# Hybrid decoder step on eight cores: the first transfers, the splitting of x and the first products in smaller pieces and another order

## The chip, the cores and the metric

The kernel runs on the 8 cores of one Trainium2 chip. Each core works on its own slice and no core waits for another. The metric is device time in microseconds (us) of the slowest core, as the median of several runs.

## What is computed

One layer of a decoder trunk for a prompt of 1024 tokens and 8 sample tokens: a half feed-forward block, a mixing block of two kinds of attention with gates, and a second half feed-forward block. The part that the change touches is the entry of the first one:

```python
def rmsnorm(x, g):
    y = xf * lax.rsqrt(jnp.mean(jnp.square(xf), axis=-1, keepdims=True) + EPS)
    return (y * g.astype(jnp.float32)).astype(x.dtype)

def half_ffn(x, pre_g, post_g, w_gate, w_up, w_down):
    h = rmsnorm(x, pre_g)
    u = jax.nn.silu(h @ w_gate) * (h @ w_up)
    return x + 0.5 * rmsnorm(u @ w_down, post_g)
```

D is 1024, the hidden width 2816, all in float32.

## The kernel before

Each core holds 1024 token columns (its own 128 and those ahead of them that it needs), with the model dimension as KD = 8 tiles of 128 rows. x comes in four **quarters** of 256 columns (`xq[0]` to `xq[3]`, 1 MB each), the weights in **chunks** of 128 x 1024 (512 KB), numbered in the order in which products first use them. Chunks 0 and 1 are gate and up columns of f = 0, chunks 2 and 3 those of f = 1. There is a ring of RING = 3 slots, for raw chunks and for split ones.

float32 accuracy is had from three reduced products. A number is split into a high part (a Copy on ACT, L613 for weights, L727 for x) and a low part (a subtraction on DVE, L619 and L732), and each product adds high x high, high x low and low x high (L654 to L656). So a product over 512 columns ("half") is 8 x 3 = 24 matmuls.

RMSNorm is folded in two. DVE multiplies x by the gain (L709, eight instructions of 256 columns to a quarter) ahead of the split. The factor of each column is found beside it: ACT squares x (L713), POOL adds the eight tiles as a tree of 4, 2 and 1 (L720, L723), PE sums over the partitions with a matmul of ones (step `pre_sum`, L2075), ACT takes the root (L698), DVE the reciprocal (L704). It is applied to the products: `gate_scale` on DVE (L1859) writes gate times factor, ACT does Silu (L1638), POOL multiplies by the factor once more (L1527), DVE multiplies with the up product (`u_f`, L1878), and ACT and DVE split the result (L1644, L1881).

The order of all work is a list written out by `schedule()`. Every engine walks through the same list and does its part of each step, in order, so a step that is late on one engine holds up all that is behind it on that engine. Steps that make a product get a PSUM bank in turn, out of 8 (`plan()`). PE waits in `pe_ready` until the chunk's low part is done and until the bank's last user has been emptied. `("ahead", step)` makes PE do a product at that place of the list while the other engines handle it at its own. `splits_at()` sets where ACT and DVE split each chunk: the first three at places given by hand, the later ones by the last use of the slot that they need.

In the order of before, PE does gate1(0,0), pre_sum 0 and 1, up1(0,0), gate1(0,1), pre_sum 2 and 3, up1(0,1), and then gate1(1,0), up1(1,0), gate1(1,1); the numbers are f and half. The transfers are issued at the start: x quarters 0, 2 and 3 on ACT's queue, chunk 0, x quarter 1, and chunks 1 and 2 on SP's queue, the gains on POOL's.

Of the kernel before, what the change touches and what calls it, by code (L numbers as in the profile page):

```python
# [22 lines left out]
P = 128  # L23
D = 1024
KD = D // P
# [9 lines left out]
HALF, QUART = NT // 2, NT // 4  # L35
# [18 lines left out]
RING = 3  # L54
# [327 lines left out]
def splits_at():  # L382
# [8 lines left out]
    at, place = {("pre_high", 0): [0], ("pre_square", 0): [1], ("pre_square", 2): [2]}, 0  # L391
# [15 lines left out]
def build(nc, A):  # L407
    ctx = ExitStack()
    with ctx:
# [185 lines left out]
        const_in, x_in = S("const_in"), [S(f"x_in{n}") for n in range(4)]  # L595
# [6 lines left out]
        def act_split(act, step):  # L602
            for n in SPLITS[step]:
# [11 lines left out]
        def dve_split(dve, step):  # L615
            for n in SPLITS[step]:
# [24 lines left out]
        def weights(step, width, off, c=0):  # L641
# [3 lines left out]
            return view(hi_of[slot]), view(lo_of[slot])  # L645

# [59 lines left out]
        def dve_pre_scale(dve, q):  # L706
            dve.wait_ge(x_in[q], 16)
            for k in range(KD):
# [6 lines left out]
        def pool_pre_squares(pool, q):  # L715

            pool.wait_ge(squares, q + 1)
# [7 lines left out]
        def act_high(act, q):  # L725
            act.wait_ge(pre_scaled, q + 1)
            act.activation(h[:, :, 0, quarter(q)], h_f[:, :, 1, quarter(q)], ACT.Copy).then_inc(h_hi_done, 1)  # L727

        def dve_pre_low(dve, q):
# [1560 lines left out]
```

## Time and profile before

| | |
|---|---|
| median of 3 runs | 1408.63 us (1408.2 to 1413.87) |
| the profiled execution | 1416.25 us |
| its span, on core 4, the slowest | 1414.4 us |
| spans of the eight cores | 1395.6 to 1414.4 us |
| PE busy | 1304.5 us, 92% of the span |
| DVE, ACT, POOL busy | 51%, 34%, 17% |

PE is TensorE, DVE VectorE, ACT ScalarE, POOL GpSimd, SP the engine that only issues transfers. Times in the rows are counted from the start of the span. "Idle before" is the time in which the engine had nothing to run, with what released it. PEclk is TensorE's granted clock as a share of 2.4 GHz. Matmul durations overlap, so the pitch between starts tells their rate.

### The profile page before, as it was taken

Reading aid. Unit: us, or ns where it says so; the run is one execution under the profiler, and the core shown is the slowest. Engines: PE = TensorE matmul, PEld = TensorE weight load, DVE = VectorE, ACT = ScalarE, POOL = GpSimd, SP = SyncE. Lnnn points to the kernel's source line nnn. Section 1 sums busy time; section 2 is a strip of 40 time slices with the busy share of each in tenths; the row PEclk is TensorE's granted clock in tenths of the full one; section 3 lists DMA queues with packets and bytes.
Section 4 is the critical chain, followed back from the end, with each engine's and each line's share of the span. In section 5 each row is a group of like instructions: output and inputs, shape, how many; then the busy total and the mean of one; then the engine's idle time right before and its main releaser. Section 6 shows DMA issues by size and latency. Waiting matters only on the chain. (4 is left out here: it accounts for less than half of the span.)

```text
span 1414.4 us, 17322 instructions; the slowest of 8 cores (1395.6 to 1414.4 us)
## 1 busy us (share of the span) xinstructions
PE 1304.5 (92%) x6790; PEld 1106.3 (78%) x6790; DVE 715.7 (51%) x1077; ACT 481.3 (34%) x843; POOL 238.7 (17%) x242
## 2 busy tenths in 40 slices
PE   2999999999999999999998678999997998978997
PEld 1788777778888888888886567688987786878997
DVE  6634343434252534344478755545443555467874
ACT  3521111111111111211156454433333333466773
POOL 3510110101101111101005551000003431130100
PEclk9999999999999999999999799899998766588999
DMA  6211133333311513111221322212035543455882
GB/s 193 60 50 51 55 69 62 72 62 68 72 57 34 134 35 116 46 44 60 70 95 52 128 60 85 83 47 68 21 110 171 162 148 126 153 191 173 287 265 81
DMA packets 45388, 138.40 MB, mean 98 GB/s; under 512 B 10075, under 2 KB 13837, under 8 KB 44211
## 3 DMA queue, kind: packets, MB, share of 16 engines
q1 hardware_dynamic: 31280, 110.12, 23.9%
q0 software_dynamic: 9184, 20.06, 7.2%
q10 hardware_dynamic: 4844, 7.12, 2.0%
q8 instruction: 55, 0.90, 0.3%
q14 instruction: 25, 0.20, 0.0%
HBM read 130.17 MB, written 9.75 MB: 99 GB/s over the span
## 5 line engine op out<-in xcount | busy, mean ns | idle before, releaser
L654 PE MATMUL ps<-h,w_hi 128*128 128x512 f32 (+3 forms) x864 | 342.5, 396 | 33.7 <-DVE h L732 24.4
L655 PE MATMUL ps<-h,w_hi 128*128 128x512 f32 (+3 forms) x864 | 340.1, 394 | 0.0
L656 PE MATMUL ps<-h,w_lo 128*128 128x512 f32 (+3 forms) x864 | 338.2, 391 | 0.0
L619 DVE TENSOR_TENSOR w_lo<-w_raw,w_hi 128x1024 fp32r<-128x1024 f32 (+1 forms) x209 | 267.0, 1283 | 123.6 <-ACT w_hi L613 122.0
L613 ACT ACTIVATE w_hi<-w_raw 128x1024 fp32r<-128x1024 f32 (+1 forms) x209 | 215.6, 1041 | 197.6 <-PE ps L656 161.1
L654 PEld LDWEIGHTS ps<-h,w_hi 128*128 128x128 f32 x864 | 165.2, 191 | 72.5 <-issue 26.3
L656 PEld LDWEIGHTS ps<-h,w_lo 128*128 128x128 f32 x864 | 164.9, 191 | 35.9
L655 PEld LDWEIGHTS ps<-h,w_hi 128*128 128x128 f32 x864 | 164.9, 191 | 35.4
L654 PE MATMUL ps<-u_hi,w_hi 128*128 128x512 f32 x352 | 138.9, 395 | 4.3 <-issue 2.8
L655 PE MATMUL ps<-u_lo,w_hi 128*128 128x512 f32 x352 | 138.2, 393 | 0.0
L656 PE MATMUL ps<-u_hi,w_lo 128*128 128x512 f32 x352 | 138.0, 392 | 0.0
L1890 DVE TENSOR_TENSOR acc<-acc,ps 128x512 f32<-128x512 f32 x160 | 106.1, 683 | 52.2 <-PE ps L656 51.3
L1527 POOL TENSOR_TENSOR gate_f<-gate_f,rinv_columns 128x512 f32<-128x512 f32 x42 | 54.5, 1298 | 452.5 <-ACT gate_f L1638 452.5
L1878 DVE TENSOR_TENSOR u_f<-ps,gate_f 128x512 f32<-128x512 f32 x44 | 30.4, 691 | 151.4 <-PE ps L656 102.3
L1644 ACT ACTIVATE u_hi<-u_f 128x512 fp32r<-128x512 f32 x44 | 27.8, 632 | 208.0 <-DVE u_f L1878 208.0
L1638 ACT ACTIVATE gate_f<-gate_f 128x512 f32<-128x512 f32 x44 | 27.8, 632 | 182.9 <-DVE gate_f L1859 182.9
L664 PE MATMUL ps<-h_own,w_hi 128*128 128x260 f32 x352 | 83.5, 339 | 4.3 <-DVE h_own L2032 4.3
L654 PEld LDWEIGHTS ps<-u_hi,w_hi 128*128 128x128 f32 x352 | 66.6, 189 | 21.6 <-issue 4.2
L1859 DVE TENSOR_TENSOR gate_f<-ps,rinv_columns 128x512 f32<-128x512 f32 x44 | 30.4, 690 | 98.9 <-PE ps L656 98.3
L2117 PE MATMUL ps<-w_hi,h 128*128 128x256 f32 (+1 forms) x264 | 78.4, 297 | 2.0 <-DVE w_lo L619 2.0
L666 PE MATMUL ps<-h_own,w_lo 128*128 128x130 f32 x352 | 79.3, 225 | 0.0
L656 PEld LDWEIGHTS ps<-u_hi,w_lo 128*128 128x128 f32 x352 | 66.8, 190 | 14.2
(326 smaller groups left out, 2030.0 us busy)
## 6 DMA issues: line engine op xcount, KB each, us to landing
w_raw<-w_chunks SPq DMA_DIRECT2D x201, 512.0 KB, 4.3
x_quarter<-x_t POOLq DMA_DIRECT2D x4, 1024.0 KB, 9.2
x_quarter<-x_t ACTq DMA_DIRECT2D x3, 1024.0 KB, 15.7
bias_rows<-bias_row POOLq DMA_DIRECT2D x3, 1024.0 KB, 45.2
w_raw<-w_chunks SPq DMA_DIRECT2D x8, 384.0 KB, 4.8
bias<-bias_rows POOLq DMA_DIRECT2D x8, 256.0 KB, 5.0
cache_rows<-cache_b ACTq DMA_DIRECT2D x4, 384.0 KB, 4.4
bias<-bias_rows POOLq DMA_DIRECT2D x8, 160.0 KB, 4.6
```

The source lines that it names most:

```text
L613: act.activation(hi_of[at][:, 0:w], raw_of[raw][:, 0:w], ACT.Copy).then_inc(w_hi_done, 1)
L619: dve.tensor_tensor(lo_of[at][:, 0:w], raw_of[raw][:, 0:w], hi_of[at][:, 0:w].bitcast(F32), ALU.subtract).then_inc(w_lo_done, 1)
L654: pe.matmul(out, hi[:, n, :], r_hi, start=(n == 0), stop=False)
L655: pe.matmul(out, hi[:, n, :], r_lo, start=False, stop=False)
L656: last = pe.matmul(out, lo[:, n, :], r_hi, start=False, stop=(n == tiles - 1))
L664: pe.matmul(bank_of(step, 2 * NO).rearrange("p (a c) -> p a c", a=2), hi[:, n, :], both, start=(first and n == 0), stop=False)
L666: last = pe.matmul(bank_of(step, NO), lo[:, n, :], both[:, 0, :], start=False, stop=(end and n == tiles - 1))
L1527: pool.tensor_tensor(gate_f[:, n % 2, :], gate_f[:, n % 2, :], rinv_all[:, half * HALF:(half + 1) * HALF], ALU.mult).then_inc(gate_scaled, 1)
L1859: dve.tensor_tensor(gate_f[:, n % 2, :], src, rinv_all[:, half * HALF:(half + 1) * HALF], ALU.mult).then_inc(emptied["dve"], 1)
L1878: dve.tensor_tensor(u_f[:, n % 2, :], src, gate_f[:, n % 2, :], ALU.mult).then_inc(emptied["dve"], 1)
L1890: dve.tensor_tensor(acc[:, m, cs], acc[:, m, cs], src, ALU.add).then_inc(emptied["dve"], 1)
L2117: pe.matmul(out, h[:, k, 0, cs], hi_of[slot][:, at], start=(k == 0), stop=False)
```

## The change

- All x quarters are issued on SP's queue between the chunks, in the order of use; quarter 0 as two halves of four tiles each. The gains go on ACT's queue.
- Scaling, high part and low part of a quarter are done in two parts of four tiles (`pre_scale`, `pre_high`, `pre_low` take a part). The semaphores count halves, and `wait_h` takes a part.
- The first three chunks are split at steps of their own (`split_high`, `split_low`).
- The products of f = 0 are made by `pe_first` in pieces of 256 columns, the first quarter of gate and up ahead of the second. All four, and gate1(1,0), are done ahead; pre_sum 0 and 1 come after the four, pre_sum 2 and 3 after gate1(1,0).
- The trees go from POOL to DVE (`pre_tree`), behind all quarters, and the halving of two rows of the gains behind them.
- ACT takes the root of one small column at the start.

```diff
@@ -135,17 +135,22 @@
 def schedule():
     s = [("start",)]
 
-    s += [("pre_scale", 0), ("pre_scale", 1), ("pre_high", 0), ("pre_low", 0), ("pre_high", 1), ("pre_low", 1)]
-    s += [("pre_square", 0), ("pre_square", 1)]
-    s += [("pre_scale", 2), ("pre_scale", 3), ("pre_high", 2), ("pre_low", 2), ("pre_high", 3), ("pre_low", 3)]
-    s += [("pre_square", 2), ("pre_square", 3)]
+    pre = lambda kind, q: [("pre_" + kind, q, part) for part in range(2)]
+    s += [("pre_scale", 0, 0), ("pre_high", 0, 0), ("split_high", 0), ("pre_low", 0, 0), ("pre_scale", 0, 1),
+          ("pre_high", 0, 1), ("split_low", 0), ("pre_low", 0, 1), ("split_high", 1), ("split_low", 1)]
+    s += pre("scale", 1) + pre("high", 1) + pre("low", 1) + [("pre_square", 0)]
+    s += pre("scale", 2) + pre("high", 2) + pre("low", 2) + [("pre_square", 1), ("split_high", 2), ("split_low", 2)]
+    s += pre("scale", 3) + pre("high", 3) + pre("low", 3) + [("pre_square", 2), ("pre_square", 3)]
+    s += [("pre_tree", q) for q in range(4)]
 
     last = FFN_ITERS - 1
+    s += [("ahead", step) for step in (("gate1", 0, 0), ("up1", 0, 0), ("gate1", 0, 1), ("up1", 0, 1))]
+    s += [("pre_sum", 0), ("pre_sum", 1), ("ahead", ("gate1", 1, 0))]
     for i in range(last):
         for f in (2 * i, 2 * i + 1):
             for half in range(2):
-                s += [("gate1", f, half)] + ([("pre_sum", 2 * half), ("pre_sum", 2 * half + 1)] if f == 0 else [])
-                s += [("gate_scale", f, half), ("up1", f, half)]
+                s += [("gate1", f, half), ("gate_scale", f, half), ("up1", f, half)]
+                s += [("pre_sum", 2), ("pre_sum", 3)] if (f, half) == (0, 0) else []
             if 4 <= f < 5 + len(BIAS_PIECES):
                 s += [("bias", f - 4)]
         if i:
...
-    at, place = {("pre_high", 0): [0], ("pre_square", 0): [1], ("pre_square", 2): [2]}, 0
+    at, place = {}, 0
...
-        def dve_split(dve, step):
-            for n in SPLITS[step]:
+        def dve_split(dve, chunks):
+            for n in chunks:
...
+        def pe_first(pe, step, q, end):
+
+            hi, lo = weights(step, P, 0)
+            out, cs = bank_of(step, QUART, q % 2 * QUART), quarter(q)
+            for k in range(KD):
+                if k % 4 == 0:
+                    wait_h(pe, q + 1, k // 4)
+                pe.matmul(out, hi[:, k, :], h[:, k, 0, cs], start=(k == 0), stop=False)
+                pe.matmul(out, hi[:, k, :], h[:, k, 1, cs], start=False, stop=False)
+                last = pe.matmul(out, lo[:, k, :], h[:, k, 0, cs], start=False, stop=(k == KD - 1))
+            if end:
+                last.then_inc(mm_done, 1)
...
-        def dve_pre_scale(dve, q):
-            dve.wait_ge(x_in[q], 16)
-            for k in range(KD):
+        def dve_pre_scale(dve, q, part):
+            dve.wait_ge(x_in[q + part if q == 0 else q + 1], 16)
+            for k in range(4 * part, 4 * part + 4):
                 last = dve.tensor_scalar(h_f[:, k, 1, quarter(q)], xq[q][:, k, :], gains[:, 0, k:k + 1], None, ALU.mult)
             last.then_inc(pre_scaled, 1)
...
+        def dve_pre_squares(dve, q):
+
+            dve.wait_ge(squares, q + 1)
             at = quarter(q)
             for n, half in enumerate((4, 2)):
-                pool.tensor_tensor(acc[:, 0:half, at], acc[:, 0:half, at], acc[:, half:2 * half, at], ALU.add
+                dve.tensor_tensor(acc[:, 0:half, at], acc[:, 0:half, at], acc[:, half:2 * half, at], ALU.add
                                    ).then_inc(pre_tree, 1)
-                pool.wait_ge(pre_tree, 3 * q + n + 1)
-            pool.tensor_tensor(acc[:, 0, at], acc[:, 0, at], acc[:, 1, at], ALU.add).then_inc(pre_tree, 1)
+            dve.tensor_tensor(acc[:, 0, at], acc[:, 0, at], acc[:, 1, at], ALU.add).then_inc(pre_tree, 1)
+
+        def act_high(act, q, part):
+            ks = slice(4 * part, 4 * part + 4)
+            act.wait_ge(pre_scaled, 2 * q + part + 1)
+            act.activation(h[:, ks, 0, quarter(q)], h_f[:, ks, 1, quarter(q)], ACT.Copy).then_inc(h_hi_done, 1)
+
+        def dve_pre_low(dve, q, part):
+
+            ks = slice(4 * part, 4 * part + 4)
+            dve.wait_ge(h_hi_done, 2 * q + part + 1)
+            dve.tensor_tensor(h[:, ks, 1, quarter(q)], h_f[:, ks, 1, quarter(q)],
+                              h[:, ks, 0, quarter(q)].bitcast(F32), ALU.subtract).then_inc(h_ready, 1)
+
+        def wait_h(eng, count, part=1):
+
+            eng.wait_ge(h_ready, 2 * (count - 1) + part + 1 if count <= 4 else 4 + count)
...
+            x_first = A["x_t"][0].rearrange("p (k t) -> p k t", k=KD)
+            sp.dma_start(xq[0][:, 0:4, :], x_first[:, 0:4, :]).then_inc(x_in[0], 16)
...
                 if n == 0:
-                    sp.dma_start(xq[1][:, :, :], A["x_t"][1].rearrange("p (k t) -> p k t", k=KD)).then_inc(x_in[1], 16)
+                    sp.dma_start(xq[0][:, 4:8, :], x_first[:, 4:8, :]).then_inc(x_in[1], 16)
+                for q in ((), (1,), (2, 3))[n] if n < RING else ():
+                    sp.dma_start(xq[q][:, :, :], A["x_t"][q].rearrange("p (k t) -> p k t", k=KD)).then_inc(x_in[q + 1], 16)
...
-                    pool.dma_start(gains[:, :, :], A["gains"].rearrange("p (n k) -> p n k", n=6)).then_inc(gains_in, 16)
...
-                elif kind == "pre_square":
-                    pool_pre_squares(pool, step[1])
...
                 if kind == "start":
-                    for q in (0, 2, 3):
-                        act.dma_start(xq[q][:, :, :], A["x_t"][q].rearrange("p (k t) -> p k t", k=KD)).then_inc(x_in[q], 16)
+                    act.dma_start(gains[:, :, :], A["gains"].rearrange("p (n k) -> p n k", n=6)).then_inc(gains_in, 16)
                     act.wait_ge(S("ones_set"), 3)
+                    act.activation(root[:, 0, 0:1], eps_c[:, 0:1], ACT.Sqrt)
+                elif kind == "split_high":
+                    act_split(act, [step[1]])
...
+                elif kind == "split_low":
+                    dve_split(dve, [step[1]])
+                elif kind == "pre_tree":
+                    dve_pre_squares(dve, step[1])
+                    if step[1] < 3:
+                        continue
                     dve.tensor_scalar(gains[:, 1, :], gains[:, 1, :], 0.5, None, ALU.mult).then_inc(gains_set, 1)
                     dve.tensor_scalar(gains[:, 5, :], gains[:, 5, :], 0.5, None, ALU.mult).then_inc(gains_set, 1)
...
-                    pe_ready(pe, step)
-                    if f == 0:
-                        wait_h(pe, 2 * half + 2)
-                    pe_wide(pe, step, KD, h_wide(half * HALF, HALF), P)
+                    if f > 0:
+                        pe_ready(pe, step)
+                        pe_wide(pe, step, KD, h_wide(half * HALF, HALF), P)
+                    elif kind == "gate1":
+                        pe_ready(pe, step)
+                        pe_first(pe, step, 2 * half, False)
+                        pe_ready(pe, ("up1", f, half))
+                        pe_first(pe, ("up1", f, half), 2 * half, False)
+                        pe_first(pe, step, 2 * half + 1, True)
+                    else:
+                        pe_first(pe, step, 2 * half + 1, True)
```

## Rows read from the trace of the kernel before

**Rows 1.** Windows table, core 4: busy us and instruction count of each engine, PEclk, DMA share, GB/s.

```profile
100.00:700.00 600.00, 600.00 (x2602) 485.55 (x2601) 244.35 (x317) 99.71 (x127) 60.73 (x51) 1.00 0.26 65
```

**Rows 2.** PE's waits from 0 to 75 us: total, times, longest.

```profile
PE ps L654 <- DVE h L732: 24.4, 1, 24.4
...
PE ps L2075 <- POOL acc L723: 5.7, 2, 3.4
```

**Rows 3.** Timeline of PE: start, duration, line, count, idle before with its releaser.

```profile
24.38 0.77 PE L654 MATMUL ps<-h,w_hi 128*128 128x512 f32 x1 [24.38 <-DVE h L732]
...
31.54 0.59 PE L2075 MATMUL ps<-acc,ones 128*128 128x256 f32 x2
...
52.28 0.99 PE L654 MATMUL ps<-h,w_hi 128*128 128x512 f32 x1
...
59.28 0.39 PE L654 MATMUL ps<-h,w_hi 128*128 128x512 f32 x1
...
70.38 0.39 PE L654 MATMUL ps<-h,w_hi 128*128 128x512 f32 x1
```

**Rows 4.** Timeline of DVE, then its scalings by tile x_quarter (ns min/median/max).

```profile
10.60 2.19 DVE L709 TENSOR_SCALAR h_scaled<-x_quarter,gains_c 128x256 f32<-128x256 f32 x8
...
24.15 1.22 DVE L619 TENSOR_TENSOR w_lo<-w_raw,w_hi 128x1024 fp32r<-128x1024 f32 x1
...
25.28 11.83 DVE L709 TENSOR_SCALAR h_scaled<-x_quarter,gains_c 128x256 f32<-128x256 f32 x16
...
45.45 3.37 DVE L704 RECIPROCAL rinv_columns<-root 128x256 f32<-128x256 f32 x2 [2.79 <-ACT root L698]
...
52.90 0.69 DVE L1878 TENSOR_TENSOR u_f<-ps,gate_f 128x512 f32<-128x512 f32 x1 [3.29 <-PE ps L2075]
...
54.28 0.69 DVE L1881 TENSOR_TENSOR u_lo<-u_f,u_hi 128x512 fp32r<-128x512 f32 x1 [0.70 <-ACT u_hi L1644]
...
60.90 0.69 DVE L1859 TENSOR_TENSOR gate_f<-ps,rinv_columns 128x512 f32<-128x512 f32 x1 [0.52 <-DVE rinv_columns L704]
...
63.74 0.69 DVE L1878 TENSOR_TENSOR u_f<-ps,gate_f 128x512 f32<-128x512 f32 x1 [2.14 <-POOL gate_f L1527]
...
L709 DVE TENSOR_SCALAR h_scaled<-x_quarter,gains_c x32: 336/345/2476, 10.6 to 36.8; 128x256 f32<-128x256 f32 x32
```

**Rows 5.** Timeline of POOL: the end of its second tree.

```profile
33.62 0.73 POOL L723 TENSOR_TENSOR acc<-acc 128x256 f32<-128x256 f32 x1
```

**Rows 6.** Windows of the start; landing of x0; SP's queue from 1300 to 1360 us.

```profile
2.00:10.00 8.00, 0.00 (x0) 0.00 (x0) 0.00 (x0) 0.15 (x1) 0.23 (x2) 1.00 0.98 253
...
10.00:22.00 12.00, 0.00 (x0) 0.00 (x0) 7.93 (x21) 7.14 (x6) 0.00 (x0) 1.00 0.97 325
...
DMA to landing us min/median/max: 9.7/9.7/9.7
...
q1 hardware_dynamic: 4684, 16.73, 85.4%
```

**Rows 7.** Timeline of ACT.

```profile
20.87 1.06 ACT L613 ACTIVATE w_hi<-w_raw 128x1024 fp32r<-128x1024 f32 x1 [0.23 <-DMA w_raw<-w_chunks]
...
21.83 3.69 ACT L713 ACTIVATE acc<-x_quarter 128x2048 f32<-128x2048 f32 x2
...
43.64 1.28 ACT L698 ACT_TABLE_LOAD   x1
...
44.94 0.84 ACT L698 ACTIVATE root<-ps,eps_c 128x256 f32<-128x256 f32 x2
```

**Rows 8.** Timeline of PE: matmuls of 256 columns back to back.

```profile
816.67 0.29 PE L2118 MATMUL ps<-w_lo,h 128*128 128x256 f32 x1
...
816.79 0.28 PE L2119 MATMUL ps<-w_hi,h 128*128 128x256 f32 x1
```

**Rows 9.** Span and mean granted clock of the fastest and the slowest core.

```profile
core 0: 1395.6 us, clock 0.949
...
core 4: 1414.4 us, clock 0.930
```

More of the change, by code:

```diff
@@ L594, in build @@
         emptied = dict(act=S("banks_emptied_by_act"), dve=S("banks_emptied_by_dve"))
-        const_in, x_in = S("const_in"), [S(f"x_in{n}") for n in range(4)]
+        const_in, x_in = S("const_in"), [S(f"x_in{n}") for n in range(5)]
         consts_done = 16 * 8
@@ L599, in build, with act_split @@
         down2_part = S("down2_parts")
-        def act_split(act, step):
-            for n in SPLITS[step]:
+        def act_split(act, chunks):
+            for n in chunks:
                 raw, at, before = RAW_SLOTS.slot[n], SPLIT_SLOTS.slot[n], SPLIT_SLOTS.before[n]
@@ L613, in act_split @@
                 act.activation(hi_of[at][:, 0:w], raw_of[raw][:, 0:w], ACT.Copy).then_inc(w_hi_done, 1)
-        def dve_split(dve, step):
-            for n in SPLITS[step]:
+        def dve_split(dve, chunks):
+            for n in chunks:
                 raw, at, w = RAW_SLOTS.slot[n], SPLIT_SLOTS.slot[n], chunk_cols(n)
@@ L713, in act_square @@
             act.activation(acc[:, :, quarter(q)], xq[q][:, :, :], ACT.Square).then_inc(squares, 1)
-        def pool_pre_squares(pool, q):
-            pool.wait_ge(squares, q + 1)
+        def dve_pre_squares(dve, q):
+            dve.wait_ge(squares, q + 1)
             at = quarter(q)
             for n, half in enumerate((4, 2)):
-                pool.tensor_tensor(acc[:, 0:half, at], acc[:, 0:half, at], acc[:, half:2 * half, at], ALU.add
+                dve.tensor_tensor(acc[:, 0:half, at], acc[:, 0:half, at], acc[:, half:2 * half, at], ALU.add
                                    ).then_inc(pre_tree, 1)
-                pool.wait_ge(pre_tree, 3 * q + n + 1)
-            pool.tensor_tensor(acc[:, 0, at], acc[:, 0, at], acc[:, 1, at], ALU.add).then_inc(pre_tree, 1)
[L725 to L729, printed above, removed]
-            dve.wait_ge(h_hi_done, q + 1)
-            dve.tensor_tensor(h[:, :, 1, quarter(q)], h_f[:, :, 1, quarter(q)],
-                              h[:, :, 0, quarter(q)].bitcast(F32), ALU.subtract).then_inc(h_ready, 1)
-        def wait_h(eng, count):
-            eng.wait_ge(h_ready, count)
+                dve.wait_ge(pre_tree, 3 * q + n + 1)
+            dve.tensor_tensor(acc[:, 0, at], acc[:, 0, at], acc[:, 1, at], ALU.add).then_inc(pre_tree, 1)
[10 more added lines that the diff above has]
+            eng.wait_ge(h_ready, 2 * (count - 1) + part + 1 if count <= 4 else 4 + count)
             if count > 4:
@@ L848, in mix_low @@
         def mix_low(eng, q, tiles, done):
-            eng.wait_ge(h_hi_done, 4 + q + 1)
+            eng.wait_ge(h_hi_done, 8 + q + 1)
             for at, to in ([(slice(0, NB), NEW)] if q == 0 else []) + [(slice(0, QUART), quarter(q))]:
@@ L1614, in _ @@
                 if step in SPLITS:
[L1615 removed]
+                    act_split(act, SPLITS[step])
                 if kind == "start":
[L1617 to L1618 removed]
+                    act.dma_start(gains[:, :, :], A["gains"].rearrange("p (n k) -> p n k", n=6)).then_inc(gains_in, 16)
                     act.wait_ge(S("ones_set"), 3)
+                    act.activation(root[:, 0, 0:1], eps_c[:, 0:1], ACT.Sqrt)
+                elif kind == "split_high":
+                    act_split(act, [step[1]])
                 elif kind == "pre_square":
@@ L1624, in _ @@
                 elif kind == "pre_high":
-                    act_high(act, step[1])
+                    act_high(act, *step[1:])
                 elif kind in ("post_sum", "mix_sum"):
@@ L1818, in _ @@
                 if step in SPLITS:
-                    dve_split(dve, step)
+                    dve_split(dve, SPLITS[step])
                 if kind == "start":
@@ L1846, in _ @@
                 elif kind == "pre_scale":
-                    dve_pre_scale(dve, step[1])
+                    dve_pre_scale(dve, *step[1:])
                 elif kind == "pre_sum":
@@ L1850, in _ @@
                 elif kind == "pre_low":
-                    dve_pre_low(dve, step[1])
+                    dve_pre_low(dve, *step[1:])
                 elif kind == "gate_scale":
```

1 line of the change is left out of this document (removed).

## The prediction

> **What bounds the kernel now.** I read first the windows table, then PE's waits, then the first 70 us engine by engine, and last the spans of the cores. From 100 to 700 us PE is busy in all 600 us at granted clock 1.00 [rows 1]: no other engine can hold it there, so whatever microseconds the start saves or loses reach 700 us unchanged. Behind that the order of work is untouched. The start is another matter: PE waits 24.4 us for h and twice, 5.7 us in all, for the trees on POOL [rows 2]. PE's rows in order of time [rows 3] give the marks: first product at 24.38, its end at 31.54, up1(0,1) from 52.28 to 59.28, and gate1(1,1), two products after up1(0,1), at 70.38. I take that last mark, because from there on both kernels have the same work left. So the question is: when does the changed kernel start gate1(1,1)?
>
> PE is not alone in setting it. DVE scales from 10.60 only, when gains and x0 have landed, works the quarters in turn, and its 16 scalings of quarters 2 and 3 take 11.83 us, where 8 alone take 2.19 [rows 4]; the median is 345 ns, the longest 2476. POOL's trees run in that stretch, the last one to 34.35 [rows 5].
>
> **Transfers.** All at once on three queues they moved 253 GB/s from 2 to 10 us and 325 GB/s from 10 to 22, DMA engines 97 to 98% busy [rows 6]. x0 (1.05 MB) landed 9.7 us after its issue, which is one of the first instructions, so at about 10.5 [rows 4, 6]; with chunk 0 (0.52 MB) beside it that is 1.57 MB, due by the rate at 2+1.57/0.253=8.2. So a landing can lie 2.3 us behind the volume; for a transfer that shares with no other queue I take 1.4, bounds 0.5 and 2.5. That one queue alone can do it is shown late in the trace: SP's queue moved 16.73 MB in 60 us, 279 GB/s, at 85% of the engines [rows 6]. So I use the same rates with the new order, in MB of running total: x0 first half 0.52, chunk 0 1.07 (gains beside it), second half 1.60, chunk 1 2.12, x1 3.17, chunk 2 3.70, x2 4.75, x3 5.79. Landings: 5.5, 7.6, 9.7, 11.7, 14.9, 16.5, 19.8, 23.1.
>
> **The chain on DVE**, with durations from [rows 4]: 4 scalings 1.1; a low half or a chunk's low part (1024 columns) 1.22 alone, 1.13 in a row (24.15 to 25.28); ACT's high part of 1024 columns 1.06 [rows 7]. S is scaling, L low part. Half 0: S 5.5 to 6.6, ACT to 7.7, L to 8.9. Half 1: S 9.7 to 10.8; low part of chunk 0 to 12.0; L to 13.1; chunk 1 to 14.2. Quarter 1: S 14.9 to 17.1, L to 19.4. Quarter 2: S 19.8 to 22.0, L to 24.3. Now ACT is late: it puts a Square (3.69 for two, [rows 7]) ahead of the high part of chunk 2, which ends at 26.0, and DVE's low part of chunk 2 stands ahead of quarter 3: to 27.2. Quarter 3: S to 29.3, L to 31.6. Then the moved work: a tree is 1024, 512 and 256 columns of one tensor_tensor form. 1.22 and 0.69 are shown; the 256-column one is not, and by the same slope is 0.42: 2.33 a tree, 9.3 for four, to 40.9. Bounds: 1.7 each if they pack as in a row with no drain between dependent steps, 3.1 if each of the three pays 0.25 more; 6.8 to 12.4 in all. Gains 0.3, chunks 3 and 4 2.3, two reciprocals 3.4: 46.9. gate_scale(0,0) runs 47.0 to 47.7.
>
> **What that holds up.** PE starts when chunk 0 is split, at 12.0 instead of 24.38. A product in pieces of 256 columns is 2x24 matmuls at a pitch of 0.12 us (816.67 to 816.79) [rows 8] instead of 24 at 0.231, (70.38-59.28)/48 [rows 3]: 5.76 for 5.54, so the four cost 0.9 more; the low clock at the start, which cost before's first product 7.16-5.54=1.6, adds 1.3 to 1.6. Quarter 0 of both products ends at 19.0, quarter 1 (ready at 18.3) at 24.8, quarter 2 at 30.5, quarter 3 (first half ready at 30.4) at 36.3. No idle there: the pieces hide the transfers. pre_sum 0 and 1 find their trees done; gate1(1,0) runs 36.9 to 42.5; pre_sum 2 follows. Then a new wait. There are 8 banks, and pre_sum 3 is the ninth product: it gets the bank of gate1(0,0), and up1(1,0) that of up1(0,0). DVE empties the first at 47.7 and the second after Silu on ACT and the multiplication on POOL: 3.53 from the start of gate_scale to the end of u_f (60.90 to 64.43) [rows 4], so at 50.5. PE idles from 42.8 to 50.5 but for pre_sum 3, where in before its wait ahead of pre_sum 3 was 3.4 [rows 2]. Nothing hides it; what is queued behind is all of the FFN.
>
> up1(1,0) restarts at the lower clock level of 1.2 GHz, as up1(0,1) did in before after its idle spell: 7.0 us for 24 matmuls (52.28 to 59.28) against 5.54. It ends at 57.5. gate1(1,1) also needs gate_scale(0,1) done; in before that ended 8.0 after u_f(0,0) (53.59 to 61.59), 1.04 of it a chunk's high part that no longer stands between: 50.5+7.0=57.5, a tie. up1(1,1) needs u_f(0,1) at 60.3, long before 63. So 57.5 against 70.38: a gain of 12.9.
>
> Costed at nothing: the gains on ACT's queue and the Sqrt at the start (both before any x has landed, ACT idle); the table load it saves ahead of root 0 (ACT would be done at 38.3, DVE asks at 43.5; if the load came back, 1.28, that slack covers it); POOL freed of the trees; the constants that POOL fetches after gate1(1,0), which move earlier in time and are asked for at f=4; more semaphore steps (halves), some 0.05 each.
>
> On table loads the row shows 1.28 us, and the next ACTIVATE starting 0.02 after it (44.92 to 44.94) [rows 7]. The Trainium skill (ScalarE: Activation LUTs, What ACT_TABLE_LOAD costs) adds a drain of about 1.38 us to each switch of set. The stretch of 7.0 above holds two switches as measured, so by the row nothing is added; if the rule's drain had to be added twice, gate1(1,1) would start at 60.3 and the gain would be 10.1. The trace speaks for the row.
>
> The sum: 1416.25 for the profiled execution (span 1414.4 on core 4) less 12.9 is 1403.3. The profiled execution lies 7.6 above the median of the runs, so on the median: 1408.63 - 12.9 = 1395.7.
>
> **Rivals.**
> A. *The scalings stay slow.* If what stretches them is not POOL's trees, quarters 2 and 3 take 11.8 instead of 4.3 again, on the chain: gain 12.9-7.5=5.4, 1403.2. Against it: the stretch ends at 37.11, 2.76 after POOL's last tree there (34.35) [rows 4, 5], and transfers can't be the cause, since quarters 0 and 1 were scaled at 2.19 while the DMA engines were 97% busy [rows 6]. The same for a mis-sized tree (12.4 for 9.3) or landings 3 us later: 1399 to 1402.
> What the Trainium skill states (SBUF — State Buffer, Who interferes with whom) speaks for my sum: a VectorE instruction that uses the shared pair of ports, and one of GpSimd, exclude each other for a whole instruction. The 2476 ns agree; without the lock, A's 1403.2 would be the time.
> B. *DVE is quicker than I think and PE never stalls*: trees at 6.8, ACT's Square not in the way (1.7), x earlier. The stall of 7.7 and the restart shrink to nothing: gate1(1,1) at 48.7, gain 21.7, 1387. It needs gate_scale(0,0) 4.9 sooner than above and u_f(0,0) 7.7 sooner; the first is possible, the second hardly.
> C. *One queue is the bound* (slower). From 2 to 22 us SP's queue had only half of the volume; if that half, some 145 GB/s, is all that one queue gives while all cores load, x3 lands at 2+5.79/0.145+1.4=43.3; quarter 3 then starts at 43.3, not 27.2, and everything behind is 16.1 later: gate1(1,1) at 73.6, 3.2 later than now, 1411.8, and more with a slower queue: at 110 GB/s x3 lands at 56, 1424. It decides against the change from x3 landing after 40.1, a rate of 158 GB/s. Against: 279 GB/s on that queue late in the trace [rows 6].
> D. *The clock in the late stage.* Core 4 has a mean granted clock of 0.930 and spans 1414.4, core 0 0.949 and 1395.6 [rows 9]: 18.8 us between cores that do the same work. Where the low level falls moves with the start. If the slowest core loses another 8 to 20 there, the time is 1404 to 1416. Runs of before spread by 5.7, which is what I give it in most cases.
>
> **How the numbers follow.** Forecast (gain 9 to 16, 1390 to 1400): 0.66. A with its milder forms: 0.14. B: 0.09. C: 0.03. D: 0.08. The likeliest gives 1395.7. The range takes in the bounds of the trees, the transfer lag and a few us of D: 1387 to 1404. 0.5% (7 us) is about what a measurement of this kernel can tell from no change. Faster by more, under 1401.6: forecast, B and a third of A, less a little for D in both: 0.82. Within: 0.14. Slower, over 1415.7: C below 130 GB/s and the end of D, 0.04.
>
> **What would show it.** PE's first matmul near 12 us, no wait over 1 us until 42, then one of about 5 before pre_sum 3 and one of 2 to 3 before up1(1,0), released by DVE; gate1(1,1) near 57.5; scalings at 0.34 us throughout; four trees on DVE in 9.3 us from about 31.6; x3 landed by 24; no table load between the start and the first Silu. It is wrong if gate1(1,1) starts after 62 or before 53, or if it starts in time and the slowest core's end does not follow.

## The result: 0.8% faster, and the profile after

The changed kernel took 1400.72 us (median of 6 runs, 1397.55 to 1474.82) beside 1411.45 us for the kernel before (6 runs, 1408.2 to 1414.44). The ratio is 0.992 with a 95% interval of 0.9899 to 0.9942. A second timing of the same changed kernel, made later as a control (C1), gave 1399.83 us and a ratio of 0.9909 (0.9878 to 0.994). (A few executions of either kernel, such as the 1474.82, are disturbed on one die; the ratios leave them out, and so do the times in the table of experiments.) The gain is 10.7 us by these medians and 8 to 14 us by the interval of the ratio; 12.9 were forecast. The forecast time was 1395.7 and the measured one lies 5.0 above it: 2.2 are missing gain, and 2.8 come from the kernel before, whose median is 1411.45 in these 6 runs and was 1408.63 in the 3 that the forecast started from.

The profiled execution took 1401.97 us, and its slowest core is core 2. The lines below are of that core if nothing else is said. The waits of PE from 0 to 75 us (in total, times, longest):

```profile
PE ps L659 <- DVE w_lo L624: 14.2, 1, 14.2
PE ps L2104 <- DVE gate_f L1888: 4.0, 1, 4.0
PE ps L672 <- DVE u_f L1907: 1.7, 1, 1.7
```

In [rows 2] PE had waited 24.4 us for h and 5.7 for POOL's trees. The first wait is 10 us shorter and now ends with the low part of chunk 0. The second has gone, and two waits for banks of PSUM stand in its place. These are the steps on the timeline of PE (start, duration, line, operation, count, idle before with its releaser), to be held against [rows 3]:

```profile
14.22 0.55 PE L659 MATMUL ps<-h,w_hi 128*128 128x256 f32 x1 [14.22 <-DVE w_lo L624]
...
44.85 0.59 PE L2104 MATMUL ps<-acc,ones 128*128 128x256 f32 x2
49.42 1.22 PE L2104 MATMUL ps<-acc,ones 128*128 128x256 f32 x2 [3.97 <-DVE gate_f L1888]
52.37 0.77 PE L672 MATMUL ps<-h,w_hi 128*128 128x512 f32 x1 [1.73 <-DVE u_f L1907]
...
59.43 0.39 PE L672 MATMUL ps<-h,w_hi 128*128 128x512 f32 x1
```

The row at 52.37 is up1(1,0). The row at 59.43 is gate1(1,1), the mark on which the prediction rests: it stood at 70.38 in [rows 3], and at 70.17 on core 2 of before. So the start gave 10.7 us on the same core. The timeline of DVE, against [rows 4]:

```profile
7.74 1.14 DVE L727 TENSOR_SCALAR h_scaled<-x_quarter,gains_c 128x256 f32<-128x256 f32 x4 [6.58 <-DMA gains_c<-gains]
...
11.84 1.14 DVE L727 TENSOR_SCALAR h_scaled<-x_quarter,gains_c 128x256 f32<-128x256 f32 x4 [0.61 <-DMA x_quarter<-x_t]
...
21.61 2.20 DVE L727 TENSOR_SCALAR h_scaled<-x_quarter,gains_c 128x256 f32<-128x256 f32 x8 [0.42 <-DMA x_quarter<-x_t]
...
31.09 2.36 DVE L752 TENSOR_TENSOR h<-h_scaled,h 128x1024 fp32r<-128x1024 f32 x2
33.37 1.95 DVE L738 TENSOR_TENSOR acc<-acc 128x1024 f32<-128x1024 f32 x2
35.35 0.42 DVE L741 TENSOR_TENSOR acc<-acc 128x256 f32<-128x256 f32 x1
...
48.67 0.69 DVE L1888 TENSOR_TENSOR gate_f<-ps,rinv_columns 128x512 f32<-128x512 f32 x1
51.53 0.69 DVE L1907 TENSOR_TENSOR u_f<-ps,gate_f 128x512 f32<-128x512 f32 x1 [2.17 <-POOL gate_f L1548]
```

There are four things to see. The first scaling starts at 7.74, not 10.60, and what released it is the landing of the gains, not of x: on all 8 cores they landed 0.2 us after the first half of x0. Eight scalings take 2.2 us in every quarter, where 16 had taken 11.83. A tree is 1.95 + 0.42 us, and the next starts 2.32 after it. And DVE is idle for only 1.9 us between 11.84 and 49.36 (0.42 and 1.44), so it, not PE, sets the pace of the start.

**A second mark.** The slowest core's time is a poor measure of a microsecond. Spans of cores of one execution differ by 22 us (1377.9 to 1400.1), though the cores do the same work, and the granted clock late in the kernel differs between them. The windows from 1100 us (start and end, length, busy time of PE, PEld, DVE, ACT and POOL with instruction counts, granted clock, DMA share, GB/s) show core 2, then core 3:

```profile
1100.00:1150.00 50.00, 47.92 (x293) 42.54 (x292) 38.35 (x75) 24.40 (x48) 24.11 (x24) 0.83 0.55 165
...
1100.00:1150.00 50.00, 45.84 (x331) 39.58 (x330) 40.38 (x83) 24.67 (x52) 27.24 (x29) 1.00 0.62 190
```

In the same stretch of time one core has a granted clock of 0.83 and the other 1.00. So each kernel is also read at its first value product, ahead of all this, as the median of the 8 cores. On core 2 that row was this in the kernel before:

```profile
796.39 0.56 PE L2117 MATMUL ps<-w_hi,h 128*128 128x256 f32 x1
```

and in the changed one

```profile
786.96 0.56 PE L2153 MATMUL ps<-w_hi,h 128*128 128x256 f32 x1
```

The medians are 796.4 and 786.9 (C1: 786.05): two traces of one kernel differ by 0.9, and a difference under about 1 us is not read as one. The gain at this mark is 9.5 to 10.3, with one trace of the kernel before.

### The profile page after: what moved, and what is told of

Read it like the earlier page. It is cut to its first block and busy times, and to the rows that moved or that the text cites. A ratio compares the mean times of both kernels' runs of the same rounds, so it can differ in the third digit from the quotient of the medians.

```text
span 1400.1 us, 17522 instructions; the slowest of 8 cores (1377.9 to 1400.1 us)
## 1 busy us (share of the span) xinstructions
PE 1298.6 (93%) x6886; PEld 1106.2 (79%) x6886; DVE 717.8 (51%) x1093; ACT 481.0 (34%) x847; POOL 219.1 (16%) x229
## 3 DMA queue, kind: packets, MB, share of 16 engines
q1 hardware_dynamic: 31856, 113.27, 25.6%
## 5 line engine op out<-in xcount | busy, mean ns | idle before, releaser
L672 PE MATMUL ps<-h,w_hi 128*128 128x512 f32 (+2 forms) x832 | 328.6, 395 | 11.4 <-DVE w_lo L624 9.7
L673 PE MATMUL ps<-h,w_hi 128*128 128x512 f32 (+2 forms) x832 | 326.5, 392 | 0.0
L674 PE MATMUL ps<-h,w_lo 128*128 128x512 f32 (+2 forms) x832 | 324.5, 390 | 0.0
L672 PEld LDWEIGHTS ps<-h,w_hi 128*128 128x128 f32 x832 | 158.3, 190 | 49.8 <-DVE w_lo L624 10.6
L674 PEld LDWEIGHTS ps<-h,w_lo 128*128 128x128 f32 x832 | 158.2, 190 | 34.4
L673 PEld LDWEIGHTS ps<-h,w_hi 128*128 128x128 f32 x832 | 158.3, 190 | 33.4
```

The costliest lines, as they stand in the source:

```text
L672: pe.matmul(out, hi[:, n, :], r_hi, start=(n == 0), stop=False)
L673: pe.matmul(out, hi[:, n, :], r_lo, start=False, stop=False)
L674: last = pe.matmul(out, lo[:, n, :], r_hi, start=False, stop=(n == tiles - 1))
```

## Experiments

All are edits of the changed kernel. "First product" is the range over cores 0, 2, 4 and 6, and so is "gate1(1,1)"; "first value" is the median of 8 cores. A ratio is to runs of the kernel before on the same chip. The runs were made on several chips, whose medians for the kernel before are 1410.84 (C1, E5, E6, E7), 1411.68 (E8, E9) and 1413.78 (E1 to E4), so ratios compare better than times.

| | first product | gate1(1,1) | first value | time | ratio |
|---|---|---|---|---|---|
| before | 24.4 (core 4) | 70.4 (core 4) | 796.4 | 1411.45 | |
| changed | 12.4-14.4 | 58.9-60.0 | 786.9 | 1399.47 | 0.992 |
| C1 the same again | 11.4-13.1 | 57.7-59.2 | 786.05 | 1398.91 | 0.9909 |
| E1 trees on POOL | 12.6-13.8 | 63.0-63.9 | 790.45 | 1406.83 | 0.9951 |
| E2 old queues | 16.2-17.4 | 62.4-65.6 | 791.9 | 1406.97 | 0.9969 |
| E3 wide products | 20.2-20.7 | 61.1-61.5 | 787.9 | 1405.57 | 0.9949 |
| E4 two trees later | 12.5-13.9 | 55.4-57.9 | 785.85 | 1401.6 | 0.9918 |
| E5 first half on ACT's queue | 15.2-16.0 | 59.6-61.1 | 788.0 | 1402.99, one run | |
| E6 bias copies on ACT's queue | 13.0-14.6 | 57.6-59.7 | 785.0 | 1397.65, one run | |
| E7 E4 and chunk 4 split later | 12.4-13.8 | 53.9-57.0 | 784.25 | 1398.65, two runs | |
| E8 E7 and E6 together | 12.6-14.2 | 55.0-56.1 | 783.55 | 1400.26 | 0.9904 |
| E9 the rest held behind the first half | 15.0-17.5 | 61.3-63.1 | 788.85 | 1404.05, one run | |

### E1: the trees back on POOL

```diff
+                elif kind == "pre_tree":
+                    pool_pre_squares(pool, step[1])
...
                 elif kind == "pre_tree":
-                    dve_pre_squares(dve, step[1])
```

(The new branch stands in POOL's program, the old one in DVE's.)

> The changed kernel with the four trees back on POOL; all else as changed. Theory (a tree on POOL costs DVE nearly as much as a tree on DVE, since it stretches what DVE runs beside it): DVE's scalings of quarters 2 and 3 take about 11 us again instead of 4.4, the low parts beside trees 2 and 3 are stretched too, POOL's last tree ends near 50 and holds its multiplication for gate_scale(0,0); gate1(1,1) starts at 58 to 61 (59.4 in the changed kernel), time within 2 us of the changed kernel's 1400.7. Rival (DVE's trees are plain load on the chain, 9.3 us, and the stretching had another cause): gate_scale(0,0) runs near 40 instead of 48.7, gate1(1,1) starts near 52 to 54, time near 1394.

Measured: gate1(1,1) at 63.0 to 63.9, first value 3.6 us later than in the changed kernel and 4.4 later than in C1, ratio 0.9951 (0.9927 to 0.9975). The time was expected within 2 us of the changed kernel's and came out more than that above it. The timeline of DVE and that of POOL in E1:

```profile
19.89 5.97 DVE L727 TENSOR_SCALAR h_scaled<-x_quarter,gains_c 128x256 f32<-128x256 f32 x8 [0.32 <-DMA x_quarter<-x_t]
...
32.23 3.74 DVE L727 TENSOR_SCALAR h_scaled<-x_quarter,gains_c 128x256 f32<-128x256 f32 x8
...
44.07 2.86 DVE L624 TENSOR_TENSOR w_lo<-w_raw,w_hi 128x1024 fp32r<-128x1024 f32 x1 [5.52 <-ACT w_hi L618]
```

```profile
20.19 3.92 POOL L738 TENSOR_TENSOR acc<-acc 128x1024 f32<-128x1024 f32 x2 [19.01 <-ACT acc L731]
24.18 0.74 POOL L741 TENSOR_TENSOR acc<-acc 128x256 f32<-128x256 f32 x1
```

From 20.19 to 24.9 POOL holds a tree, and the eight scalings beside it take 5.97 us instead of 2.20. The eight beside the second tree take 3.74, and a low part of a chunk 2.86 instead of 1.23. The tree itself is 4.7 us there and 2.3 on DVE. So rival A falls: it is POOL's tree that stretches the scalings, not the transfers. The cost was larger than expected (63.0 to 63.9 against 58 to 61). The scalings of quarters 2 and 3 took 9.7 us, not 11, so it isn't these. On core 2 PE waited 5.9 us for h that it never waits for in the changed kernel, so it was through with the slot of chunk 3 late; ACT could split that chunk only at 42.91, DVE stood for the 5.52 us in the last row of DVE above, and then the low parts of chunks 3 and 4 took 2.86 and 2.07 us beside the last tree. That tree ended at 49.8, as expected, and gate_scale at 52.55 did not wait for it.

### E2: the old queues

```diff
-            sp.dma_start(xq[0][:, 0:4, :], x_first[:, 0:4, :]).then_inc(x_in[0], 16)
...
+                    act.dma_start(xq[0][:, 0:4, :], x_first[:, 0:4, :]).then_inc(x_in[0], 16)
+                    act.dma_start(xq[0][:, 4:8, :], x_first[:, 4:8, :]).then_inc(x_in[1], 16)
```

(x1 stays behind chunk 0 on SP's queue, x2 and x3 go behind x0 on ACT's, the gains on POOL's.)

> The changed kernel with the transfers issued as before: x quarters 0 (in halves), 2 and 3 on ACT's queue, quarter 1 on SP's behind chunk 0, gains on POOL's. Theory (arrivals start the chain on DVE): scaling starts at 10.6 instead of 7.7, chunk 1 lands near 21 and DVE, which has its low part ahead of quarter 1, stands until 22; quarter 3's low parts end near 39.4 instead of 33.4; gate1(1,1) starts near 65, gain over before only 5, 1406. Rival (DVE's load is the limit, not the arrivals): less than 2 us later than the changed kernel, 1402.

Measured: gate1(1,1) at 62.4 to 65.6, as expected, first value 5.0 us later than in the changed kernel (5.9 later than in C1), ratio 0.9969 (0.9931 to 1.0007), so by the time of the slowest core E2 is not told apart from the kernel before. Three rows of DVE:

```profile
10.24 1.14 DVE L727 TENSOR_SCALAR h_scaled<-x_quarter,gains_c 128x256 f32<-128x256 f32 x4 [9.08 <-DMA gains_c<-gains]
...
14.47 1.14 DVE L727 TENSOR_SCALAR h_scaled<-x_quarter,gains_c 128x256 f32<-128x256 f32 x4 [0.75 <-DMA x_quarter<-x_t]
...
19.75 1.23 DVE L624 TENSOR_TENSOR w_lo<-w_raw,w_hi 128x1024 fp32r<-128x1024 f32 x1 [1.79 <-ACT w_hi L618]
```

The first row is 2.5 us after the changed kernel's 7.74, and its releaser is the gains, not x. On all 8 cores the gains, on POOL's queue, landed at 10.0 to 10.4 us and the first half of x0 at 6.9 to 8.6. So that first delay is the price of the gains' queue, which E2 moves together with x. It isn't what lasts: the next scaling waits for the second half of x0, and the low part of chunk 1 for the high part that ACT began as the chunk landed at 18.64 (13.23 in the changed kernel). That row is 4.5 us later than the changed kernel's 15.25, and 3.8 of it are left where the last low part of h starts (34.90 for 31.09) and where the last tree ends. At the mark the queues and the order of the transfers, taken together, are the largest single part of the gain. No run moves the gains alone.

### E3: the first four products 512 wide

```diff
-                        pe_first(pe, step, 2 * half, False)
-                        pe_ready(pe, ("up1", f, half))
-                        pe_first(pe, ("up1", f, half), 2 * half, False)
-                        pe_first(pe, step, 2 * half + 1, True)
+                    if f == 0:
+                        wait_h(pe, 2 * half + 2)
+                    pe_wide(pe, step, KD, h_wide(half * HALF, HALF), P)
```

> The changed kernel with the products of f = 0 as 24 matmuls of 512 columns again, same places in the order. Theory (the restart of PE is set by DVE's chain and the banks, so PE's early start is mostly given back in the stall): first product at 21.3 instead of 14.2, PE nearly without a stall before up1(1,0) (at most 3 us), which starts near 54 instead of 52.4; gate1(1,1) near 61; time 1 to 3 us above the changed kernel, 1402 to 1404. Rival (the pieces are what brings the gain): the 7 us of later start come through whole, 1407 to 1408.

Measured: first product at 20.2 to 20.7, gate1(1,1) at 61.1 to 61.5, first value 787.9. PE's waits from 0 to 75 us:

```profile
PE ps L672 <- DVE h L752: 20.3, 1, 20.3
PE ps L672 <- DVE u_f L1907: 2.2, 1, 2.2
PE ps L672 <- DVE gate_f L1888: 0.9, 1, 0.9
```

The first product comes 6 us later, but gate1(1,1) only about 2 and the first value 1.0 (1.9 against C1), hardly more than two traces of one kernel differ. By time E3 is worse than that (ratio 0.9949, 0.9922 to 0.9976, beside 0.992), but the two intervals overlap. What the pieces save at the front is mostly given back as a wait for the banks: with them PE is early and waits 5.7 us, without them it waits 3.1.

### E4 and E7: two trees behind the first gate result

```diff
-    s += [("pre_tree", q) for q in range(4)]
+    s += [("pre_tree", q) for q in range(2)]
...
-                s += [("gate1", f, half), ("gate_scale", f, half), ("up1", f, half)]
-                s += [("pre_sum", 2), ("pre_sum", 3)] if (f, half) == (0, 0) else []
+                first = (f, half) == (0, 0)
+                s += [("gate1", f, half), ("gate_scale", f, half)] + ([("pre_tree", 2)] if first else []) + [("up1", f, half)]
+                s += [("ahead", ("up1", 1, 0)), ("pre_tree", 3), ("pre_sum", 2), ("pre_sum", 3)] if first else []
```

E7 also has ACT and DVE split chunk 4 at another step, so that it does not stand ahead of the reciprocals:

```diff
         for n in range(RING, N_CHUNKS):
+            if n == 4:
+                at["up1", 0, 1] = [n]
+                continue
```

> The changed kernel with another order: trees 0 and 1 only ahead of the first reciprocals, tree 2 between gate_scale(0,0) and u_f(0,0), tree 3 behind it, and PE makes up1(1,0) ahead, before pre_sum 2 and 3, in the eighth bank. Theory (the stall of PE at the banks is set by DVE's trees and is real time): gate_scale(0,0) at 44 to 45 instead of 48.7, PE busy to about 51, then a stall of 3 to 4 us before gate1(1,1), which starts near 56 at the lower clock; 1.5 to 3 us better than the changed kernel, 1398. Rival (DVE's total load to gate_scale(0,1) is what counts, the order doesn't matter): gate_scale(0,1) ends at 58.9 as in the changed kernel and gate1(1,1) starts no earlier than 59, time 1400.7 or 1.5 more for the low clock.

> The reordered kernel (trees 2 and 3 behind gate_scale(0,0), up1(1,0) ahead) with chunk 4 split at up1(0,1) instead of at pre_sum 0. Theory (DVE's chain from quarter 3 on sets the start of gate1(1,1)): gate_scale(0,0) 1.9 to 2.7 us earlier, near 42, gate_scale(0,1) ends near 55 instead of 57.1, gate1(1,1) starts there, first value product 1.5 to 2 us earlier than in the reordered kernel, 784 on most cores; 1396 to 1399. Rival (ACT's roots and PE's sums are the limit there): less than 0.7 us.

Measured: E4 first value 785.85, 1.05 earlier than the changed kernel and 0.2 than C1, so not told apart from it. E7 784.25, 1.8 to 2.65 earlier; its time of 1398.65 us is that of C1, 1398.91. In E4 DVE starts the first gate result 4.25 us earlier than the changed kernel (48.67), but the second only 1.8 earlier (58.17):

```profile
44.42 0.69 DVE L1889 TENSOR_TENSOR gate_f<-ps,rinv_columns 128x512 f32<-128x512 f32 x1
...
56.38 0.69 DVE L1889 TENSOR_TENSOR gate_f<-ps,rinv_columns 128x512 f32<-128x512 f32 x1
```

The work of DVE is the same, so most of PE's wait moved behind one more product instead of going away: on core 2 it is 5.5 us in all in E4 and 4.2 in E7, for 5.7 in the changed kernel. It agrees with the 9.3 us of trees standing on the path: two taken off the first wait stand in the next.

### E5 and E9: why the first half of x0 landed late

E5 gives that transfer ACT's queue, behind the gains:

```diff
-            sp.dma_start(xq[0][:, 0:4, :], x_first[:, 0:4, :]).then_inc(x_in[0], 16)
...
+                    act.dma_start(xq[0][:, 0:4, :], A["x_t"][0].rearrange("p (k t) -> p k t", k=KD)[:, 0:4, :]).then_inc(x_in[0], 16)
```

> The changed kernel with the first half of x quarter 0 on ACT's queue behind the gains; all else on SP's. Theory (the first half landed at 7.6 and not 5.5 because of how slowly the first 2 to 4 us of transfers flow, whichever queue issues): DVE's first scaling again at 7 to 8, gate1(1,1) within 1 us of the changed kernel. Rival (one queue alone ramps up slowly): first scaling near 6, and everything on DVE 1.5 to 2 us earlier.

Measured: the first scaling starts at 9.4 to 11.0 us on the 8 cores, where it started at 6.3 to 8.7 in the changed kernel (median of cores 7.3) and at 5.4 to 7.7 in C1 (median 7.0). Both the expectation (7 to 8) and its rival (near 6) missed:

```profile
9.99 1.14 DVE L727 TENSOR_SCALAR h_scaled<-x_quarter,gains_c 128x256 f32<-128x256 f32 x4 [8.83 <-DMA x_quarter<-x_t]
```

Here the releaser is x0 itself. On the other queue the transfer is slower, not faster: it lands at 9.3 to 10.9, and chunk 0, now the first on SP's queue, at 4.4 to 7.2 on the six cores that show it. What had stood behind the half is then under way beside it from the start. That this is the cause is argued: in E5 the half also stands behind the gains and is issued 0.45 us later, and no run separates these. E9 goes the other way and holds everything behind it:

```diff
             sp.dma_start(xq[0][:, 0:4, :], x_first[:, 0:4, :]).then_inc(x_in[0], 16)
+            sp.wait_ge(x_in[0], 16)
             for n in range(N_CHUNKS):
```

> The changed kernel, but SyncE waits for the first half quarter of x before it issues weight chunk 0 and all behind it. It asks why that half lands at 6.3 to 8.7 us and not at the 5.5 of the prediction. If what stands behind it on the queue takes a share of the 16 engines while it is under way, it lands by 5.5 on every core and the first scaling starts at 5.5 to 6; chunk 0 then lands about 4.5 to 5 us after that, the first product starts 1 to 2 us later than the 12.4 to 14.4 of the changed kernel. Rival: the first transfer is slow by itself, in the first microseconds of all 8 cores, and lands at 6.3 to 8.7 as before; everything behind it is then 4 to 5 us late and the first product starts at 16 to 18.

Measured: the first scaling starts at 5.17 to 5.92 on all 8 cores, median 5.5. In E9, C1 and the changed kernel alike the gains release it, but they land only 0.2 us behind x; x itself landed at 5.0 to 5.7 in E9, 5.2 to 7.5 in C1 and 6.0 to 8.4 in the changed kernel. The first of DVE's rows on core 2, and then PE's first:

```profile
5.46 1.14 DVE L727 TENSOR_SCALAR h_scaled<-x_quarter,gains_c 128x256 f32<-128x256 f32 x4 [4.30 <-DMA gains_c<-gains]
```

```profile
15.43 0.55 PE L659 MATMUL ps<-h,w_hi 128*128 128x256 f32 x1 [15.43 <-DVE w_lo L624]
```

So the first explanation holds: what stands behind a transfer on the same queue takes a share of the engines while it is under way, and that costs it 1.5 to 1.8 us by the medians. Its rival, a first transfer slow by itself, falls. As a change it is worth nothing. All else is issued 4 us later; on core 2 chunk 0 still lands at 8.8 (8.9 in the changed kernel), but the second half of x0 at 13.0 for 11.8 and x1 at 18.3 for 16.5. The first product was expected 1 to 2 us later and came 2.6 to 3.1 later.

### E6 and E8: the copies of the bias row

Between gate1(1,1) and the first value product the changed kernel gives back some of what the start had won: by the medians of the 8 cores it was 10.5 us ahead at gate1(1,1) and 9.5 at the first value product (C1: 11.5 and 10.3). PE waits for a chunk on four cores there, 0.7 to 3.6 us; in the kernel before it waited on core 6 alone, 0.3 us. Core 7 of the changed kernel, PE's waits from 100 to 740 us:

```profile
PE ps L672 <- DVE w_lo L624: 3.6, 3, 1.7
```

Ahead of it POOL is held at the copy of the next piece of the bias row; its multiplication stands behind that copy, and DVE waits for the multiplication. Timeline of POOL and then of DVE, core 4 of the changed kernel:

```profile
317.90 1.10 POOL L1522 DMA_DIRECT2D bias_rows<-bias_row  x1 [25.46 <-issue]
319.02 1.30 POOL L1548 TENSOR_TENSOR gate_f<-gate_f,rinv_columns 128x512 f32<-128x512 f32 x1
```

```profile
320.40 0.69 DVE L1907 TENSOR_TENSOR u_f<-ps,gate_f 128x512 f32<-128x512 f32 x1 [17.75 <-POOL gate_f L1548]
```

The releaser is given as "issue", so what holds POOL is not shown by the row. The landings show it: on this core the first five of the six copies landed at 197.9, 243.7, 271.0, 317.6 and 362.5, and the next copy started each time 0.3 to 0.5 us after that (198.4, 244.0, 271.3, 317.9, 362.8). The same holds in the kernel before. A copy of 1 MB takes 45.3 us to land (median). E6 issues the copies from ACT's queue:

```diff
-                elif kind == "bias" and step[1] < len(BIAS_PIECES):
...
-                    pool.wait_ge(emptied["dve"], PRODUCTS[step].empty)
-                    pool.dma_start(bias_rows[g].ap()[:, :, c0:c1], ...
...
+                elif kind == "bias" and step[1] < len(BIAS_PIECES):
...
+                    act.wait_ge(emptied["dve"], PRODUCTS[step].empty)
+                    act.dma_start(bias_rows[g].ap()[:, :, c0:c1], ...
```

> The changed kernel with the six bias stores issued on ACT's queue instead of POOL's. Theory (POOL stands in the issue of a bias store and holds its multiplication, so DVE and at last PE wait): DVE's waits of 15 to 18 us for POOL's multiplication near 320 us are gone and PE waits for nothing between 100 and 740 us on any core; first value product at 786 to 786.5 on all cores; 0 to 1.5 us better than the changed kernel. Rival (the chunks' own transfers are late, crowded by the stores): the same waits of 0.3 to 4 us for a low part on some cores.

Measured: from 100 to 740 us PE waits on no core at all, and the first value product starts at 785.0 (786.9 and 786.05 without the edit). An issue costs ACT 0.6 to 1.3 us and nothing waits behind it; the wait for POOL is gone from DVE's list (in the changed kernel 32.2 us in 3 times on core 4). The stretch from gate1(1,1) to the first value product tells it best. It takes 726.2 to 726.3 us on seven cores of the kernel before (727.2 on the core that waits), 725.7 to 730.7 in the changed kernel, with a median of 727.0 (C1: 727.4), and in E6 again 726.2 to 726.3 on seven cores and 725.9 on one. So the copies on POOL, with the start moved forward, made the loss.

E8 has both E7's and E6's edits. (Its expectation calls chunk 4 split a step earlier; as in E7 it is split later. The copies are six, not five.)

> The changed kernel with two edits that were measured alone: two of the four trees put off behind the first gate result with one wide product drawn ahead (chunk 4 split a step earlier), and the five copies of the bias row out to DRAM issued from ScalarE's queue and not from GpSimd's. If the two stretches are independent (the first ends before 62 us, the copies lie at 150 to 500 us), the first value product starts at 782.5 to 783.5 us (median of cores; 786.9 and 786.1 in the two traces of the changed kernel, 785.0 with the copies alone, 784.25 with the reorder alone), no PE wait for w_lo is left between 100 and 740 us, and the time is 1397 to 1399. Rival: the wait taken from GpSimd comes back as PE idle elsewhere (a queue of ScalarE's held by the copies): then the mark stays at 784 to 785 and the time at 1400.

Measured: first value 783.55, as forecast within the noise, no wait of PE from 100 to 740 us, but 1400.26 us (1393.24 to 1401.03), ratio 0.9904 (0.9874 to 0.9934), for forecast 1397 to 1399. At the mark E8 is 2.5 to 3.4 us ahead of the changed kernel; in the time of the slowest core nothing of it can be told (C1: 0.9909). Its cores' spans run from 1373.2, with a mean granted clock of 0.954, to 1397.7, with 0.931.

## Why the prediction was right, and where it missed

The mechanism was right, the sizes of some of its terms were not: DVE's chain sets the start, and the wait for banks replaces that for the trees. The sum was 2.2 us too generous (12.9 for 10.7, by the medians of the runs and at gate1(1,1) on core 2 alike), by these steps. In the forecast's likeliest case the gain was to be 9 to 16 us, which holds, and the time 1390 to 1400 us, which was just missed. That the time lies within the wide range says less than that.

- **Transfers: wrong, and this is the term that was mis-sized.** Forecast against core 2: first half of x0 5.5 / 7.5, chunk 0 7.6 / 8.9, second half 9.7 / 11.8, chunk 1 11.7 / 13.2, x1 14.9 / 16.5, x2 19.8 / 21.6, x3 23.1 / 25.6 (23.1 to 24.0 on six other cores). I had counted the queue as if it served one transfer after another at the full rate of [rows 6]. Neither held. The windows of the changed kernel on core 2 (columns as above):

```profile
2.00:6.00 4.00, 0.00 (x0) 0.00 (x0) 0.00 (x0) 0.70 (x2) 0.00 (x0) 1.00 0.81 128
6.00:10.00 4.00, 0.00 (x0) 0.00 (x0) 1.14 (x4) 1.08 (x2) 0.00 (x0) 1.00 0.98 279
```

  From 2 to 6 us it moved 128 GB/s for the 253 assumed; over the other cores of the run 171 to 231. And E9 showed that the later transfers share: without them the half lands at 5.3 on this core. The chain is 2.2 us late at the first scaling and 1.8 at that of quarter 2; of these only the last 0.4 are a wait for x2 itself. The 1.8 are carried to the end of the chain.
- **Gains: costed at nothing, wrong by 0.2 us.** They were to be in before any x. They landed 0.2 us after the first half of x0 on all 8 cores and released the first scaling.
- **DVE chain: right but for that.** Quarter 2 scales from 21.61 (19.8 forecast), the last low part ends at 33.4 (31.6), the trees take 9.36 (9.3), gate_scale starts at 48.67 (47.0), u_f ends at 52.2 (50.5). Each is 1.7 to 1.8 late, so the durations themselves were right to 0.1.
- **Scalings: right.** 2.2 for 2.2, and E1 shows what they would have been beside POOL. The Trainium skill's rule (SBUF — State Buffer, Who interferes with whom), that such instructions of VectorE and GpSimd exclude each other, agrees with both traces: 2.20 without and 5.97 with a tree beside them.
- **First product: 12.0 forecast, 12.4 to 14.4 measured**, for the same reasons. It costs nothing by itself, since PE waits later anyway.
- **The new stall: right in place, smaller in size.** PE idled 4.0 and 1.7 us where about 5 and 2 to 3 were forecast. PE comes to it later, as its own pieces are late too (pre_sum 2 at 44.85, not 42.5).
- **Restart: mis-sized but on core 2.** There up1(1,0) runs from 52.37 to 59.43, 7.06 for 7.0, and that is luck: on the other seven cores it took 7.4 to 8.5 us, as more of its matmuls came at the low level's pitch (0.43 us between starts, 0.23 afterwards).
- **Table loads: right.** The other 7.0 of the prediction, from the end of u_f(0,0) to that of gate_scale(0,1), took 6.6 us (52.22 to 58.86), ahead of the 59.43, with two switches of table in it. ACT's rows on core 2:

```profile
52.90 1.28 ACT L716 ACT_TABLE_LOAD   x1
54.20 0.84 ACT L716 ACTIVATE root<-ps,eps_c 128x256 f32<-128x256 f32 x2
55.05 1.28 ACT L1661 ACT_TABLE_LOAD   x1
```

  Nothing has to be added. The drain of 1.38 us a switch that the Trainium skill states (ScalarE: Activation LUTs, What ACT_TABLE_LOAD costs) is not seen: the next ACTIVATE starts 0.02 us after the load. The load at the start took 1.28 us as well, and none came then until that of the first Silu at 40.48.
- **"Reach 700 us unchanged": wrong by about 1 us.** [Rows 1] were of core 4 with PE busy throughout, and they stay true of the kernel before. But each of POOL's copies of the bias starts when the one before has landed, not when PE has got so far. From the first to the fifth issue on core 4 it was 151.7 us before and 154.7 after. When the products came 11 us earlier, POOL's fifth issue came only 8.2 us earlier (326.07 to 317.90), the hold grew from 22.45 to 25.46 us, and the slack between POOL and PE was used up. I had read a busy PE as slack without bound.
- **Rivals.** A is excluded by E1's reverse, B by the 7.8 us between the products at 44.61 and 52.37, C by 311 GB/s on that queue from 10 to 22 us and by DVE's scaling of quarter 3 at 28.82, which did not wait for x3. D was no cause of the gain, which is there at 787 us; with spans 22 us apart it makes the slowest core's time less certain than what E4 to E8 move.

The parts, each by what its removal costs at the first value product: trees 3.6, queues and transfer order 5.0, pieces 1.0, together 9.6 of a gain of 9.5. Against C1 they are 4.4, 5.9 and 1.9, together 12.2 of 10.3, so that the first sum fits so well is partly luck. Each part was removed only with the others in place, and the order of the products and the places of the first chunks' splits were never taken back.

What stays open: why the first 4 us move less on one queue. Summed over the 8 cores it is 1593 to 1720 GB/s from 2 to 6 us in the eight traces with the new queue order (changed, C1, E1, E3, E4, E6, E7, E8), 2260 before and 1985 in E2. It goes with the number of queues, but E5, with two, has 1772, and no run separates that number from the order and the size of the transfers.

## What to carry to other kernels

A landing time from running totals can come out too early, here by 2 us for the first transfer: several transfers under way on one queue share the engines. So the one that the first computation needs should be small and few should be issued close behind it, unless these are needed just as soon. When a start is shortened, look for every chain in the middle that runs by the DMA engines (a copy whose issue holds an in-order engine), since it does not shorten with the rest. And where the slowest core's time depends on a granted clock that differs between cores, set a mark ahead of that stretch and compare edits there, over all cores.

## What the runs showed of the hardware

POOL's issue of a copy of the bias (1 MB, 45 us to land) waited until the copy before had landed and so held POOL for 17.6 to 27.5 us, while the same issue on ACT's queue took 0.6 to 1.3 us and held nothing. A first transfer of 0.52 MB landed at 5.0 to 5.7 us with only the 24 KB of the gains beside it, at 5.2 to 8.4 with the queue filled behind it, and at 9.3 to 10.9 behind the gains and beside a second, filled queue. The gains landed at 10.0 to 10.4 us from POOL's queue (E2) and at 5.3 to 8.6 from ACT's (changed kernel and C1). DVE's low part of a chunk took 1.23 us alone and up to 2.86 beside POOL's tree, so the stretch is not confined to the scalings.
